# Probability times values of the prompt's attention, from fp32 products to split fp32r products

## The chip, the cores and the metric

One core of a Trainium2 chip runs the whole kernel. The metric is the device time of one execution in microseconds (us); lower is better.

## The reference

A step of one transformer layer in fp32, for a prompt of 1024 rows and for 8 sample rows that attend over 4096 cached positions each. The part that the change touches is the attention of the prompt (8 heads of 64 dims, F the running sum of the forget gates):

```python
s = jnp.einsum('bqhd,bkhd->bhqk', q_blk, k) * scale
s = s + (F_blk[..., :, None] - Fh[..., None, :])
s = jnp.where(kpos[None, :] <= qpos[:, None], s, NEG_INF)
p = jax.nn.softmax(s, axis=-1)
return jnp.einsum('bhqk,bkhd->bqhd', p.astype(v.dtype), v)
```

Around it stand the projection of x to q, k, v, forget gates and pooling inputs, a pooling mixer, the output projection `w_o`, a layer norm, a gated feed-forward network of 2816 hidden units and a second layer norm. k and v of the prompt are outputs too.

## The kernel before, in words

Most products keep fp32 precision by splitting each operand in two fp32r parts (high: a rounded copy by ScalarE; low: the operand less its high part, by VectorE or GpSimd) and adding three fp32r products (high-high, high-low, low-high). XH, XL hold x so; WH, WL a weight tile.

The stage of the change is a loop over 64 slots x = 0 to 63 (plus two that drain it), written out for every engine in the same order. Slot x has pair of heads p = x // 16, s = x % 16, head s // 8 of the pair and query block i = s % 8 (128 rows). Because of the causal mask, block i has (i + 1) x 128 keys, so the eight slots of a head grow from 128 to 1024 columns. In slot x:

- TensorE computes the scores of x into S (two PSUM banks, one buffer, L1232 and L1236), then, in some slots, a turn of the pair's values (`vn`, s = 1), of its keys (`kn`, s = 11) or of the pair before (`ct`, s = 2), then a chunk of the projection of later tiles (L1180, 128 x 344), the turns of the exponentials of x - 1 (i + 1 transposes, L1193) into TB, a second chunk, and at the end probability times values of x - 2 (`weighted_values`, L1239 to L1249). The chunks of a pair are shared out over its slots by `product_steps`, more to slots with small i.
- VectorE adds the row bias, scales and takes the minimum of scores (L1694), into L. That frees S. Then come splits of the next keys and queries (L1580, L1586), reductions of the sample's keys (L1603, 32 of them in slots 9 to 48), for even x - 1 the copy of TB to PT (L1737), the reciprocal of the row sums (L1741), and the output of x - 2, scaled by it, into AO (L1755).
- ScalarE takes the exponential of x with its row sums (L972), keeps the projection's products (L877), for odd x - 1 copies TB to PT (L991), and makes high parts (L887, L894).
- GpSimd multiplies sample keys by their query (L755) and makes low parts of weights (L764).
- SP issues the loads: two cached pages to one of KE = 4 key slots each time (`early_keys`), row biases, weights.

PT has two buffers of fp32. In `weighted_values` the probabilities are stationary (128 keys x 128 rows) and the values move (64 columns); the 128 x 64 output has the rows in its partitions. So the finished outputs of a pair are gathered in AO and turned (`turn_pair`, L1251) to have the dims in the partitions, as the output projection wants them; ScalarE copies them to ACC (`keep_pair`, L909 to L915).

TB, OB and S are each used in a fixed order (`T`, `O`, `U`); every use waits until the use before was read. After the last slot: the turn of the last pair, the turns of the sample's columns (L1321), the last pooling mixer, the splits of attention and pooling (`cat_rows_hi`, L936, and L1633) and the output projection (L1370).

Of the kernel before, what the change touches and what calls it, by code (L numbers as in the profile page):

```python
# [51 lines left out]
KE = 4  # L52
# [158 lines left out]
def build(nc, t):  # L211
    ctx = ExitStack()
    with ctx:
# [13 lines left out]
        ACC = sb("ACC", [P, RT, D])  # L227
        AR = sb("AR", [P, 10 * D + 16])
# [22 lines left out]
        rinv = sb("rinv", [P, 2])  # L251
# [77 lines left out]
        PT = [AR[:, n * D:(n + 1) * D] for n in (2, 3)]  # L329
        NF = [AR[:, n * D:(n + 1) * D] for n in (4, 5)]  # L330
        AO = AR[:, 6 * D:7 * D]
        VST = AR[:, 8 * D:9 * D]
        KN = AR[:, 9 * D:10 * D]
        VN = [ACC[:, 5, :], AR[:, 7 * D:8 * D]]
# [26 lines left out]
        def window(g):  # L361

            return WIN_AT[g % 2]

# [34 lines left out]
        for x, p, s in slots():  # L399
# [3 lines left out]
            torder += [("ct", p - 1)] if s == 2 and p >= 1 else []  # L403
# [4 lines left out]
        T = numbered(torder + [("ct", PAIRS - 1), ("sn", 0), ("sn", 1), "un"] + [("x1", i) for i in range(RT)])  # L408
        O = numbered(["ft", "c", ("pv", 0), ("q", 0), ("pv", 1), ("pv", 2), ("q", 1)] + [("pv", x) for x in range(3, SLOTS)]
# [30 lines left out]
        kn_st, vn_st, e_done, inv_done = sem("kn_st"), sem("vn_st"), sem("e_done"), sem("inv_done")  # L440
        pads, u_win, u_tail, d_done = sem("pads"), sem("u_win"), sem("u_tail"), sem("d_done")
# [31 lines left out]
        def _(sp):  # L473
# [33 lines left out]
            def query_weights(p):  # L507
# [8 lines left out]
                sp.dma_start(KE_SLOTS[2 + p % 2], t["w_in"][3 * p]).then_inc(qw_ld[p % 2], 16)  # L516
# [325 lines left out]
        def _(act):  # L842
# [11 lines left out]
            def keep(n, m):  # L854
# [4 lines left out]
                elif 3 <= n < 3 * PAIRS:  # L859
# [5 lines left out]
                    elif p >= 2:  # L865
                        act.wait_ge(conv_lo, 6 * (p - 2) + 6)
                        act.wait_ge(tb_full, T["kn", p - 2] + 1)
                elif n >= 3 * PAIRS:
# [4 lines left out]
                    if g == 1:  # L873
                        act.wait_ge(ob_full, O["pv", SLOTS - STEPS - 1] + 1)
                        act.wait_ge(vn_st, 16 * (PAIRS - 1))
# [20 lines left out]
            def store_rows(kind, p):  # L896
                act.wait_ge(tb_free, T[kind, p] + 1)
                src, dst, stored = (KN, t["k_p"], kn_st) if kind == "kn" else (VN[p % 2], t["v_p"], vn_st)
# [10 lines left out]
            def keep_pair(p):  # L909
                act.wait_ge(tb_full, T["ct", p] + 1)  # L910
                if p == 0:
                    act.wait_ge(g_st, 16 * NB)
                elif p == 2:
                    act.wait_ge(k_red, EARLY)
                act.copy(ACC[:, p, :], TB).then_inc(tb_free, 1)  # L915
# [13 lines left out]
            def cat_rows_hi(half, k):  # L929
                act.wait_ge(pt_full, 3 * NWT)  # L930
                if k < PAIRS:
                    act.wait_ge(tb_free, T["ct", k] + 1)
# [35 lines left out]
            for x, p, s in slots():  # L968
# [6 lines left out]
                if s == 2 and p >= 1:  # L975
                    keep_pair(p - 1)
# [34 lines left out]
            for k in CATORDER[:3]:  # L1011
                cat_rows_hi(0, k)
            keep_pair(PAIRS - 1)
            for k in CATORDER[3:]:
# [1187 lines left out]
```

## Time and profile before

| what | value |
|---|---|
| median of 3 runs | 1400.32 us (1399.83 to 1400.73) |
| the profiled execution | 1399.55 us, its span 1397.7 us |
| TensorE, matmul | busy 96% |
| TensorE, weight load | busy 77% |
| VectorE, ScalarE, GpSimd | busy 49%, 26%, 39% |
| granted TensorE clock, mean | 0.989 of full |

A row of a view names the engine (PE TensorE, PEld its weight loads, DVE VectorE, ACT ScalarE, POOL GpSimd, SP SyncE), the line, the operation, and output and inputs by tile with their shapes. Times of a timeline are in us from the start of the span. The columns of a stretch are: from and to, its length, busy us and instructions of PE, PEld, DVE, ACT and POOL, the mean granted TensorE clock as a share of 2.4 GHz, the busy share of the DMA engines, and GB/s. A bracket tells how long the engine was idle before the instruction and whose work ended that. Matmuls of one group overlap, so a matmul's price is the distance between starts, not its duration.

### The profile page before, as it was taken

What the parts mean: (1) busy time and instruction counts of PE and PEld (TensorE: products, weight loads), DVE (VectorE), ACT (ScalarE), POOL (GpSimd) and SP (SyncE); (2) the same over time, 40 slices, a digit from 0 to 9 for tenths busy, and PEclk for the clock granted to TensorE, in tenths of its full rate; (3) what the DMA queues carried; (4) which work ended last, traced back from release to release, by engine and by line L of the source; (5) the groups of instructions that cost most, each with busy time, mean ns of one, the idle gap of its engine ahead of it and who ended that gap; (6) DMA issues with size and microseconds to landing.
All of it is one profiled execution on the core that took longest, in us unless ns stands there. A gap on an engine that the chain in (4) does not pass through costs nothing.

```text
span 1397.7 us, 21277 instructions
## 1 busy us (share of the span) xinstructions
PE 1343.1 (96%) x7605; PEld 1079.0 (77%) x7605; DVE 691.0 (49%) x1033; ACT 360.1 (26%) x527; POOL 548.8 (39%) x260
## 2 busy tenths in 40 slices
PE   7999999999989889999999999999999999999996
PEld 5889999999879887677777777777777776666665
DVE  4745665653556582554636354554634234311236
ACT  4524444443331332112111211121211202111025
POOL 1014554704100037665576747576662212021014
PEclk9999999999989999999999999999999999999998
DMA  7334453511125217777777777778685544566623
GB/s 267 97 122 143 142 172 112 160 45 50 46 86 219 95 50 224 258 247 240 226 252 249 262 245 232 241 225 268 199 282 179 186 146 168 197 253 257 256 92 121
DMA packets 111625, 255.55 MB, mean 183 GB/s; under 512 B 12832, under 2 KB 22945, under 8 KB 106136
## 3 DMA queue, kind: packets, MB, share of 16 engines
q1 hardware_dynamic: 102240, 247.53, 53.0%
q10 hardware_dynamic: 8320, 4.19, 1.1%
q0 software_dynamic: 960, 2.47, 0.5%
q8 instruction: 60, 0.98, 0.3%
q14 instruction: 45, 0.37, 0.1%
HBM read 244.25 MB, written 10.12 MB: 182 GB/s over the span
## 4 chain that ended last, share of the span: by engine, by line
PE 83%; DVE 6%; DMA 3%; issue 2%; ACT 2%; SPq 2%; POOL 1%; ACTq 0%; DVEq 0%; POOLq 0%
PE PSM L1422 30%; PE PSM L1440 15%; PE PSM L1180 11%; PE PSM L1370 6%; PE PSM L1246 4%; PE PSM L1462 4%; PE PSM L1193 3%; PE PSM L1232 3%; PE PSM L1507 1%; PE PSM L1401 1%; SPq L477 1%; SPq L482 1%; PE PSM L1520 1%; DMA WR<-xT 1%; DMA WR<-w_in 1%
## 5 line engine op out<-in xcount | busy, mean ns | idle before, releaser
L815 POOL TENSOR_TENSOR WL<-WR,WH 128x1024 fp32r<-128x1024 f32 x55 | 131.8, 2398 | 429.7 <-ACT WH L1034 429.7
L755 POOL TENSOR_TENSOR AR<-AR,QB 128x1024 f32<-128x1024 f32 x96 | 232.4, 2438 | 98.2 <-DMA AR<-cache_k 85.7
L1422 PE MATMUL PSM<-XH,WH 128*128 128x512 f32 x672 | 215.7, 402 | 0.0
L1422 PE MATMUL PSM<-XH,WL 128*128 128x512 f32 x672 | 210.7, 394 | 0.0
L1422 PE MATMUL PSM<-XL,WH 128*128 128x512 f32 x672 | 210.7, 395 | 0.0
L1963 DVE TENSOR_TENSOR ACC<-ACC,PSM 128x512 f32<-128x512 f32 x160 | 108.8, 684 | 142.8 <-PE PSM L1440 142.6
L1422 PEld LDWEIGHTS PSM<-XH,WH 128*128 128x128 f32 x672 | 121.9, 188 | 53.3 <-issue 27.6
L1034 ACT CAST WH<-WR 128x1024 fp32r<-128x1024 f32 x55 | 57.5, 1047 | 367.9 <-PE PSM L1422 190.8
L1440 PE MATMUL PSM<-R 128*128 128x512 f32 x528 | 149.5, 391 | 0.0
L1422 PEld LDWEIGHTS PSM<-XH,WL 128*128 128x128 f32 x672 | 126.3, 188 | 29.9
L1422 PEld LDWEIGHTS PSM<-XL,WH 128*128 128x128 f32 x672 | 126.2, 188 | 29.6
L1440 PE MATMUL PSM<-WH,R 128*128 128x512 f32 x352 | 141.5, 402 | 3.8 <-DVE R L1954 3.8
L1603 DVE TENSOR_REDUCE AR<-AR 128x16 f32<-128x1024 f32 x80 | 96.8, 1211 | 87.8 <-POOL AR L755 87.8
L1180 PE MATMUL PSM<-XH,WH 128*128 128x344 f32 x384 | 133.8, 348 | 0.0
L1180 PE MATMUL PSM<-XH,WL 128*128 128x344 f32 x384 | 123.3, 321 | 0.0
L1180 PE MATMUL PSM<-XL,WH 128*128 128x344 f32 x384 | 123.2, 321 | 0.0
L1440 PEld LDWEIGHTS PSM<-R 128*128 128x128 f32 x528 | 99.5, 188 | 21.8
L1440 PEld LDWEIGHTS PSM<-WH,R 128*128 128x128 f32 x352 | 66.5, 189 | 32.6 <-issue 17.0
L972 ACT ACTIVATE AR<-AR,negm 128x128 f32<-128x128 f32 (+3 forms) x64 | 49.7, 777 | 154.5 <-DVE negm L1694 154.5
L1950 DVE TENSOR_TENSOR AR<-AR,PSM 128x1024 f32<-128x1024 f32 x22 | 26.8, 1220 | 113.4 <-PE PSM L1422 107.5
L1180 PEld LDWEIGHTS PSM<-XH,WH 128*128 128x128 f32 x384 | 73.2, 191 | 2.2 <-issue 1.1
L1180 PEld LDWEIGHTS PSM<-XL,WH 128*128 128x128 f32 x384 | 73.2, 191 | 0.7 <-issue 0.7
(258 smaller groups left out, 2149.7 us busy)
## 6 DMA issues: line engine op xcount, KB each, us to landing
AR<-cache_v SPq DMA_DIRECT2D x256, 256.0 KB, 3.4
AR<-cache_k SPq DMA_DIRECT2D x192, 256.0 KB, 3.5
AR<-ws SPq DMA_DIRECT2D x37, 1024.0 KB, 6.4
WR<-ffn SPq DMA_DIRECT2D x66, 512.0 KB, 5.0
WR<-w_in SPq DMA_DIRECT2D x20, 512.0 KB, 4.3
ACC<-cache_k SPq DMA_DIRECT2D x32, 256.0 KB, 2.9
WR<-cache_k SPq DMA_DIRECT2D x32, 256.0 KB, 3.0
WR<-w_o SPq DMA_DIRECT2D x5, 1024.0 KB, 4.9
```

The costliest lines, as they stand in the source:

```text
L755: pool.tensor_tensor(keys, keys, QB[:].rearrange("p (o n) -> p o n", o=1).to_broadcast([P, KP, AW]), ALU.mult).then_inc(k_mul, 1)
L815: pool.tensor_tensor(lo, WR[:, raw_weight(e), :], hi.bitcast(F32), ALU.subtract).then_inc(ffn_lo, 1)
L972: act.activation(L[x % 2][:, 0:w], L[x % 2][:, 0:w], ACT.Exp, scale=-1.0, bias=negm[:, x % 2:x % 2 + 1], accum_out=rsum[:, x % 2:x % 2 + 1 ...
L1034: act.copy(weight_slot(kind, f)[0], WR[:, raw_weight(e), :]).then_inc(ffn_hi, 1)
L1180: ins = pe.matmul(third(n, m), w[a][:, tile_slot(n), k * P:(k + 1) * P], x[b][:, k, m * TH:(m + 1) * TH], start=(k == 0 and (a, b) == PART ...
L1246: ins = pe.matmul(ob[:, 0:HD], PT[v % 2][:, kt * P:(kt + 1) * P], VN[p % 2][:, kt * P + hh * HD:kt * P + hh * HD + HD], start=(kt == 0), s ...
L1370: ins = pe.matmul(output_bank(n), (XH, XL)[a][:, k, i * P:(i + 1) * P], wo[b][k // 4][:, k % 4, :], start=(r == 0 and at == 0), stop=(r == ...
L1422: ins = pe.matmul(out[:, hc], (hi, lo)[a][:, k * P:(k + 1) * P], x[b][:, k, hc], start=(k == 0 and n == 0), stop=(k == KC - 1 and n == 2))
L1440: ins = pe.matmul(PSM[:, 2 + n % 4, :], R2[:, 2 * r + a, i * P:(i + 1) * P], w[b][:, half * HALF:(half + 1) * HALF], start=(r == 0 and m = ...
L1462: ins = pe.matmul(PSM[32 * j:32 * j + H, 6, :], PR[:, c * CH + j, :], VR[c % 2][:, j * AW:(j + 1) * AW], start=(c == 0), stop=last, skip_g ...
L1603: dve.tensor_reduce(out[:, c * KP:(c + 1) * KP, :].rearrange("p j h -> p (j h)"), keys.rearrange("p (a n) -> p a n", n=HD), AX.X, ALU.add) ...
L1963: dve.tensor_tensor(cols, cols, PSM[:, 2 + n % 4, :], ALU.add).then_inc(d_free, 1)
```

## The change

- Probabilities: ScalarE copies TB to the high half of PT, VectorE subtracts it for the low half, in every slot. PT has one buffer, as fp32r, with high and low part of a 128-key block side by side (256 columns).
- Values: ScalarE makes their high part and the fp32 copy that is stored, VectorE the low part. High and low dims of a head (64 + 64) are one stationary operand of 128.
- Each block of 128 keys is then one product, [V high | V low] stationary, [P high | P low] moving, and the output has dims in its partitions: V high x P high and V high x P low in partitions 0 to 63, V low x P high in 64 to 127. (V low x P low is computed there too and not used.)
- The inverse row sums are spread over 64 partitions by a transpose into the same bank. VectorE adds the three parts and multiplies, right to the pair's place in ACC (HOME). The turn of pairs, AO and `keep_pair` go.
- `weighted_values(x - 2)` stands right behind the scores of x, no longer at the slot's end, and VectorE's output of x - 2 right behind the key splits.
- KE goes from 4 to 3. HOME of pair 0 lies in a keys' buffer and is copied out by ScalarE in slot 18.

```diff
-KE = 4
+KE = 3
-        PT = [AR[:, n * D:(n + 1) * D] for n in (2, 3)]
+        PT = SPLIT[:, 2 * D:4 * D].rearrange("p (k a n) -> p k a n", k=RT, a=2)
+        VHL = SPLIT[:, 6 * D:8 * D].rearrange("p (k h a n) -> p k h a n", k=RT, h=2, a=2)
+        HOME = [ACC[:, 7, :], ACC[:, 1, :], ACC[:, 2, :], ACC[:, 3, :]]
...
             for i in range(HRT):
                 if i == 2:
-                    sp.wait_ge(tb_full, T["ct", PAIRS - 1] + 1)
-                    sp.wait_ge(vn_st, 16 * PAIRS)
+                    sp.wait_ge(ob_full, O["pv", SLOTS - 1] + 1)
...
+            def value_rows(p):
+                act.wait_ge(tb_full, T["vn", p] + 1)
+                if p >= 1:
+                    act.wait_ge(ob_full, O["pv", STEPS * p - 1] + 1)
+                    act.wait_ge(vn_st, 16 * p)
+                act.copy(VHL.rearrange("p k h a n -> p (k h) a n")[:, :, 0, :], TB.rearrange("p (k n) -> p k n", n=HD))
+                act.copy(VN, TB).then_inc(vn_kept, 1)
...
                 v = x - 1
-                if 0 <= v < SLOTS and v % 2:
-                    w = (v % RT + 1) * P
+                if 0 <= v < SLOTS:
+                    n = v % RT + 1
                     act.wait_ge(tb_full, T["t", v] + 1)
-                    if v >= 2:
-                        act.wait_ge(ob_full, O["pv", v - 2] + 1)
-                    act.copy(PT[1][:, 0:w], TB[:, 0:w]).then_inc(tb_free, 1)
+                    if v >= 1:
+                        act.wait_ge(ob_full, O["pv", v - 1] + 1)
+                    act.copy(PT[:, 0:n, 0, :], TB[:, 0:n * P].rearrange("p (k n) -> p k n", n=P)).then_inc(pt_hi, 1)
...
             def weighted_values(v):
+                claim_ob(O["pv", v])
+                pe.wait_ge(inv_done, v + 1)
+                pe.transpose(OB[0:HD, 2 * P:3 * P], rinv[:, i, hh:hh + 1].to_broadcast([P, HD]), ident[:])
                 pe.wait_ge(tb_free, T["t", v] + 1)
                 pe.wait_ge(tb_free, T["vn", p] + 1)
                 for kt in range(i + 1):
-                    ins = pe.matmul(ob[:, 0:HD], PT[v % 2][:, kt * P:(kt + 1) * P],
-                                    VN[p % 2][:, kt * P + hh * HD:kt * P + hh * HD + HD],
-                                    start=(kt == 0), stop=(kt == i))
+                    ins = pe.matmul(OB[:, 0:2 * P], VHL[:, kt, hh].rearrange("p a n -> p (a n)"),
+                                    PT[:, kt].rearrange("p a n -> p (a n)"), start=(kt == 0), stop=(kt == i))
                 ins.then_inc(ob_full, 1)
-            def turn_pair(p):
-                claim_tb(T["ct", p])
-                pe.wait_ge(ob_free, O["pv", STEPS * p + STEPS - 1] + 1)
-                turn(lambda i: AO[:, i * P:(i + 1) * P]).then_inc(tb_full, 1)
...
             for x, p, s in slots():
                 if x < SLOTS:
                     scores(x, p, s)
+                if x >= 2:
+                    weighted_values(x - 2)
...
-                if x >= 2:
-                    weighted_values(x - 2)
...
+            def output_rows(v):
+                rows, dims = slice(i * P, (i + 1) * P), slice(64 * hh, 64 * hh + HD)
+                dve.wait_ge(ob_full, O["pv", v] + 1)
+                out = HOME[q][dims, rows]
+                link(dve.tensor_reduce(out, OB[0:HD, 0:2 * P].rearrange("p (a n) -> p n a", a=2), AX.X, ALU.add))
+                link(dve.tensor_tensor(out, out, OB[HD:P, 0:P], ALU.add))
+                dve.tensor_tensor(out, out, OB[0:HD, 2 * P:3 * P], ALU.mult).then_inc(ob_free, 1)
...
                 v = x - 1
                 if 0 <= v < SLOTS:
-                    if v % 2 == 0:
-                        dve.wait_ge(tb_full, T["t", v] + 1)
-                        dve.tensor_copy(PT[0][:, 0:w], TB[:, 0:w]).then_inc(tb_free, 1)
+                    dve.wait_ge(pt_hi, v + 1)
+                    dve.tensor_tensor(PT[:, 0:i + 1, 1, :], TB[:, 0:(i + 1) * P].rearrange("p (k n) -> p k n", n=P),
+                                      PT[:, 0:i + 1, 0, :].bitcast(F32), ALU.subtract).then_inc(tb_free, 1)
                     dve.wait_ge(e_done, v + 1)
-                    dve.reciprocal(rinv[:, v % 2:v % 2 + 1], rsum[:, v % 2:v % 2 + 1]).then_inc(inv_done, 1)
+                    dve.reciprocal(rinv[:, i, hh:hh + 1], rsum[:, v % 2:v % 2 + 1]).then_inc(inv_done, 1)
...
-                    dve.tensor_scalar(AO[:, i * P + hh * HD:i * P + hh * HD + HD], OB[:, 0:HD],
-                                      rinv[:, v % 2:v % 2 + 1], None, ALU.mult).then_inc(ob_free, 1)
```

## Rows read from the trace of the kernel before

**Rows 1.** The page: busy time and share of the span.

```profile
PE 1343.1 (96%) x7605; PEld 1079.0 (77%) x7605; DVE 691.0 (49%) x1033; ACT 360.1 (26%) x527; POOL 548.8 (39%) x260
```

**Rows 2.** Busy time by stretch, slots 8 to 15.

```profile
98.20:134.30 36.10, 35.38 (x257) 34.46 (x257) 20.32 (x44) 16.16 (x31) 14.77 (x8) 1.00 0.61 197
```

**Rows 3.** Chain of waits, pieces in order: start us, us, what.

```profile
136.38 1.06 PE PSM L1246 x10
...
143.82 0.87 PE PSM L1193 x8
...
153.90 1.73 PE PSM L1246 x16
```

**Rows 4.** Timeline, VectorE's score passes L1694 of slots 10 to 19.

```profile
117.11 0.56 DVE L1694 CUSTOM_DVE_ANT_0 AR<-PSM,AR 128x384 f32<-128x384 f32 x1 [0.18 <-PE PSM L1236]
120.50 0.69 DVE L1694 CUSTOM_DVE_ANT_0 AR<-PSM,AR 128x512 f32<-128x512 f32 x1 [0.29 <-PE PSM L1236]
126.21 0.82 DVE L1694 CUSTOM_DVE_ANT_0 AR<-PSM,AR 128x640 f32<-128x640 f32 x1 [0.52 <-PE PSM L1236]
130.03 0.96 DVE L1694 CUSTOM_DVE_ANT_0 AR<-PSM,AR 128x768 f32<-128x768 f32 x1 [0.53 <-PE PSM L1236]
134.29 1.09 DVE L1694 CUSTOM_DVE_ANT_0 AR<-PSM,AR 128x896 f32<-128x896 f32 x1 [0.65 <-PE PSM L1236]
138.53 1.23 DVE L1694 CUSTOM_DVE_ANT_0 AR<-PSM,AR 128x1024 f32<-128x1024 f32 x1 [0.76 <-PE PSM L1236]
142.40 0.29 DVE L1694 CUSTOM_DVE_ANT_0 AR<-PSM,AR 128x128 f32<-128x128 f32 x1
148.02 0.42 DVE L1694 CUSTOM_DVE_ANT_0 AR<-PSM,AR 128x256 f32<-128x256 f32 x1
156.13 0.56 DVE L1694 CUSTOM_DVE_ANT_0 AR<-PSM,AR 128x384 f32<-128x384 f32 x1 [0.18 <-PE PSM L1236]
161.01 0.69 DVE L1694 CUSTOM_DVE_ANT_0 AR<-PSM,AR 128x512 f32<-128x512 f32 x1 [0.29 <-PE PSM L1236]
```

**Rows 5.** Timeline, TensorE's output projection, first and last of 34 products.

```profile
430.02 0.28 PE L1370 MATMUL PSM<-WH,XH 128*128 128x256 f32 x1
...
433.93 0.28 PE L1370 MATMUL PSM<-WL,XH 128*128 128x256 f32 x1
```

**Rows 6.** Timeline, last score pass and first turns of the sample's columns.

```profile
378.70 1.22 DVE L1694 CUSTOM_DVE_ANT_0 AR<-PSM,AR 128x1024 f32<-128x1024 f32 x1
...
389.91 1.86 PE L1321 MATMUL PSM<-ident_sb,SC 128*8 128x128 f32 x8 [1.19 <-ACT ACC L915]
```

**Rows 7.** VectorE, groups by line and form (count, busy us, mean ns, idle before).

```profile
L1755 DVE TENSOR_SCALAR AR<-PSM,rinv 128x64 f32<-128x64 f32 x64 | 18.2, 284 | 99.5 <-PE PSM L1246 99.0
L1810 DVE TENSOR_TENSOR XL<-PSM,XH 128x1024 fp32r<-128x1024 f32 x8 | 9.8, 1220 | 3.6 <-ACT XH L1042 3.5
L1822 DVE TENSOR_REDUCE mxp<-AR 128x8 f32<-128x256 f32 x5 | 3.2, 636 | 0.2
```

**Rows 8.** ScalarE, groups by line and form.

```profile
L972 ACT ACTIVATE AR<-AR,negm 128x1024 f32<-128x1024 f32 x8 | 9.2, 1152 | 23.3 <-DVE negm L1694 23.3
L991 ACT COPY AR<-PSM 128x1024 f32<-128x1024 f32 x8 | 8.1, 1015 | 8.8 <-PE PSM L1193 8.8
```

**Rows 9.** DMA issues: early keys, to landing.

```profile
ACC<-cache_k SPq DMA_DIRECT2D x32, 256.0 KB, 2.9
```

**Rows 10.** GpSimd, groups by line and form: the product of early keys.

```profile
L755 POOL TENSOR_TENSOR ACC<-ACC,QB 128x1024 f32<-128x1024 f32 x16 | 37.8, 2382 | 32.9 <-DVE R L1586 21.7 <-DMA QB<-q_d 10.8 <-DMA ACC<-cache_k 0.5
```

**Rows 11.** Busy time by stretch (columns as rows 2).

```profile
60.00:64.00 4.00, 2.33 (x15) 2.04 (x14) 2.15 (x2) 3.43 (x4) 0.00 (x0) 1.00 0.44 131
64.00:68.00 4.00, 3.52 (x20) 3.51 (x20) 3.96 (x8) 1.36 (x6) 0.00 (x0) 0.74 0.90 264
68.00:72.00 4.00, 3.26 (x18) 2.70 (x16) 3.40 (x6) 0.13 (x1) 0.00 (x0) 0.83 0.06 15
```

**Rows 12.** Timeline, a gap of TensorE in slot 49.

```profile
302.69 0.33 PE L1193 MATMUL PSM<-ident_sb,AR 128*128 128x128 f32 x1 [1.40 <-DVE AR L1729]
```

More of the change, by code:

```diff
@@ L227, in build @@
         ACC = sb("ACC", [P, RT, D])
+        with nc.sbuf_tensor("SPLIT", [P, 8 * D], F32R) as SPLIT:
+            pass
         AR = sb("AR", [P, 10 * D + 16])
@@ L407, in build @@
         U = numbered(order + [("w", 0)])
-        T = numbered(torder + [("ct", PAIRS - 1), ("sn", 0), ("sn", 1), "un"] + [("x1", i) for i in range(RT)])
-        O = numbered(["ft", "c", ("pv", 0), ("q", 0), ("pv", 1), ("pv", 2), ("q", 1)] + [("pv", x) for x in range(3, SLOTS)]
+        T = numbered(torder + [("sn", 0), ("sn", 1), "un"] + [("x1", i) for i in range(RT)])
+        O = numbered(["ft", ("pv", 0), "c", ("pv", 1), ("q", 0), ("pv", 2), ("pv", 3), ("q", 1)] + [("pv", x) for x in range(4, SLOTS)]
                     + ["sp", "sw"])
@@ L867, in keep @@
                         act.wait_ge(tb_full, T["kn", p - 2] + 1)
+                        if p == 2:
+                            act.wait_ge(home_done, 1)
                 elif n >= 3 * PAIRS:
@@ L896, in store_rows @@
             def store_rows(kind, p):
-                act.wait_ge(tb_free, T[kind, p] + 1)
-                src, dst, stored = (KN, t["k_p"], kn_st) if kind == "kn" else (VN[p % 2], t["v_p"], vn_st)
+                if kind == "kn":
+                    act.wait_ge(tb_free, T["kn", p] + 1)
+                else:
+                    act.wait_ge(vn_kept, p + 1)
+                src, dst, stored = (KN, t["k_p"], kn_st) if kind == "kn" else (VN, t["v_p"], vn_st)
                 act.dma_start(dst[:, p * P:(p + 1) * P].rearrange("(i q) n -> q i n", q=P),
@@ L907, in key_rows, with keep_home @@
                 store_rows("kn", p)
[L909 to L915, printed above, removed]
+            def value_rows(p):
[5 more added lines that the diff above has]
+                act.copy(VN, TB).then_inc(vn_kept, 1)
+            def keep_home(p):
+                act.wait_ge(ob_free, O["pv", STEPS * p + STEPS - 1] + 1)
+                act.wait_ge(g_st, 16 * NB)
+                act.copy(ACC[:, p, :], HOME[p]).then_inc(home_done, 1)
             def output_hi(m):
@@ L974, in _ @@
                                    ).then_inc(e_done, 1)
-                if s == 2 and p >= 1:
-                    keep_pair(p - 1)
+                if s == 1 and p < PAIRS:
+                    value_rows(p)
+                if s == 2 and p == 1:
+                    keep_home(p - 1)
                 if s == 3 and p < PAIRS:
@@ L1009, in _ @@
                     output_hi(0)
[L1011 to L1014, printed above, removed]
+            for k in CATORDER:
                 cat_rows_hi(0, k)
@@ L1294, in _ @@
                     turn(lambda i: VST[:, i * P:(i + 1) * P]).then_inc(tb_full, 1)
-                if s == 2 and p >= 1:
-                    turn_pair(p - 1)
                 if s == 11 and p + 1 < PAIRS:
@@ L1704, in _ @@
                     key_lo(p, 1, 1)
+                if x >= 2:
+                    output_rows(x - 2)
                 for n in range(EARLY):
```

65 lines of the change are left out of this document (30 added, 35 removed).

## The prediction

> **What bounds the kernel now.** I read the page's busy shares first: TensorE is busy 96% of the span [rows 1]. The change touches the attention of the prompt, slots 0 to 63, some 64 to 386 us; so the next view is the busy time by stretch. In eight slots of that stage TensorE works 35.4 of 36.1 us, VectorE 20.3, ScalarE 16.2 [rows 2]. The reader is to see that the stage is TensorE's, with 2% of slack, and that the other two have room on average. The chain of waits says the same from the other side: it runs over TensorE's products, turns and probability times values, hardly over anything else [rows 3]. That average is what the change will use up, so I then read the slots singly: the starts of VectorE's score pass give the length of each, 3.4 to 5.7 us apart from the one where a pair's values are turned [rows 4].
>
> **TensorE's bill.** Now a probability block times values is an fp32 product of 64 columns, two records each. Groups of 10 and 16 records take 1.06 and 1.73 us in the chain [rows 3], so a record is 0.112 us and a block 0.223. The new one is a single fp32r product of 256 columns; the output projection has these, 33 steps from 430.02 to 433.93 us, 0.1185 us each [rows 5]. So a block gets 0.105 us cheaper. There are 36 blocks a head, 288 in all. Of these, 267 lie ahead of the end of the stage: -28.0 us. By the Trainium skill (FP8 and Floating Point Precision, the precision list) true fp32 is four passes; four times 64 columns are the 256 that the new one moves, and by that rule alone this term would be nothing and the change a loss of over 20 us. The measured spacing of today's records already is the old price, so I take the rows.
>
> Added: one turn per output, 64, that spreads the inverse sums over the head's dims. Eight turns take 0.87 us [rows 3], so 0.11 each; 61 of them: +6.7. Removed: the turns of a pair. The slot that has one is 4.88 us long, its twin without one 3.39 [rows 4]; three times 1.49: -4.5. The copies out of TB that go with it are ScalarE's and had cover; the one that stays (home of pair 0) has it too.
>
> The end of the stage: from the last score pass to the first turn of the sample's columns are 11.2 us [rows 6]. New: pass 1.2, exponential 1.15, high part of 896 columns 0.9, low part 1.1, handing over 0.2; then values 0.95, turn 0.87, drain 0.25, high 1.0, low 1.2, values 1.05, which is 10.2 with 0.3 for handing over: -1.0. Sum of what TensorE saves: 28.0 - 6.7 + 4.5 + 1.0 = **26.8 us**.
>
> **What takes it back.** Each slot now hands one block row from engine to engine with no slot in between: VectorE's score pass of x, ScalarE's exponential of x, its copy of the high part of x-1 (behind that exponential in its queue), VectorE's low part of x-1, the reciprocal, and only then TensorE's values of x-1, which stand right behind the scores of x+1. Before, the values came at the end of slot x+1, a copy went to one engine alone, and PT had two buffers. VectorE's queue also waits there: the score pass of x+1 is behind the low part. Prices: pass 1.22 and exponential 1.15 for 1024 columns, ScalarE's copy from PSUM 1.02, some 0.12 less for each 128 fewer; a subtraction from PSUM is 1.22 for 1024 columns as the pass is, so 1.09 for 896 [rows 4, 7, 8].
>
> - Last slot of a head (i = 7): 1.22 + 1.15 + 0.90 + 1.09 + 0.15, with 0.2 for handing over: 4.7 us. TensorE's own work there is 3.87 now [rows 4], less six blocks (0.63) plus the turn (0.11): 3.35. It stands 1.3 us.
> - First slot of the next head (i = 0): eight turns come late in it. Values 0.94, chunk 1.41, turns 0.87, drain 0.25, high 1.02, low 1.22 and 0.1: 5.8 us against 5.62 - 0.73 + 0.11 = 5.0 [rows 4]. 0.75 us.
> - i = 6: 0.45, i = 5: 0.05, i = 4: 0.4. Here VectorE's own queue is the longer: pass, output, key reduction or split of 1.2, low part and reciprocal are 4.0 to 4.3 us against 3.6, 3.95 and 3.8.
>
> The output's cost on VectorE: it was one scaling, 0.28 us [rows 7]. It becomes a reduction of 128 pairs out of PSUM, an addition and a multiplication of 128 elements, linked. A 128-column pass is 0.29 [rows 4]. For the reduction of 256 elements the bounds are 0.42 (a 256-column pass) and 0.64 (a strided reduction of 256 in SBUF) [rows 4, 7]. I take 0.42, as it reads PSUM as the passes do; in all 1.05 us. By the Trainium skill (VectorE: DVE Perf Modes, the tier table) a reduction runs at one element a cycle whatever its source; by that it is the lower bound, and the upper one would add 0.22 us where VectorE's queue rules, some 5 us in all.
>
> That is 2.95 us in a head whose slots i = 4 to 7 all have a key reduction, 2.7 in one where they have not, 17.0 for heads 0 to 5. Slots 19 and 35 (i = 3, no turn) have two key reductions, and VectorE's queue comes to 4.75 us against some 3.8, the length of the slot after it [rows 4]: +1.8. In the last pair TensorE has a tile more to work on, so only its i = 7 and i = 0 stand: +1.2. Values of a pair: TB is held by ScalarE's two copies of 1.0 and VectorE's subtraction instead of one copy; key splits hide all but 0.3 each: +0.8. Together **20.8 us**.
>
> Key slots 4 to 3: free. A load is asked for three reductions ahead, at least two slots or 8 us, and needs 3 us of landing [rows 9] and GpSimd's 2.4 us [rows 10]. Its cover gone, a reduction holds VectorE's queue and the next score pass. The entry loads, row biases and query weights on SP keep their places; the two x rows at the end wait for the last values instead of the pair's turn, earlier, and stay ahead of the output weights. Extra waits of ScalarE (values' store, home) are met long before.
>
> 26.8 - 20.8 = 6.0 us gained. The profiled execution was 1399.55 us, its span 1397.7; so its counterpart is 1393.6. The median of the runs is 0.8 us above the profiled one: **1394.3 us**.
>
> **Rivals.**
> - A: the hand-over is mostly covered. If the waits are met before TensorE comes to them, only the saving of 26.8 counts, less some 5 us for i = 7 alone: 1400.3 - 22 = 1378. For it: the averages [rows 2]. Against: the values stand in order in TensorE's queue, so a wait there can't be caught up. Chance 0.2.
> - B: the work only moves. TensorE's saving and the standing are equal within what can be told: 1400. Chance 0.18.
> - C, slower: the hand-over is dearer than its durations. It is five instructions on two engines; 0.3 us more in i = 4 to 7 and 0 of each of the six heads is 9 us, and the strided reduction at its upper bound 5 more: 1408. It decides from 0.2 us more per slot on. For it: each hand-over ends in a wait, such as the 0.5 to 0.8 us that VectorE waits for scores now [rows 4], and I allow only 0.2 to 0.3 for the latencies of four of them. Chance 0.13.
> - D, slower: the clock. TensorE's granted clock fell from 2.4 to 1.2 GHz behind a stretch where it was busy 2.33 of 4 us: the mean is 0.74 and 0.83 in the next two, which loses 0.26 + 0.17 of 4 us, 1.7 us. It did not fall behind a single gap of 1.4 us [rows 11, 12]. The new stands at i = 7 and i = 0 come two together; if each of eight heads cost as much, that is 13.6: 1408. The Trainium skill (TensorE: Matmul & The Clock Gate, HAM oscillation) tells of waits that recur with each round putting the engine back to half speed every time. Chance 0.07, since the stretches around stay over 80% busy.
>
> **How the numbers follow.** A measurement of this kernel can tell about 0.2%, 2.8 us, from nothing. My forecast (a gain of 3 to 13 us) has 0.42, and with A that is 0.62 for faster; 0.18 for the same; C and D 0.2 for slower. The range goes down to A, less its lower half, and up to the lower part of C and D: 1379 to 1405. The forecast's own range is 1387 to 1397.5.
>
> **What the profile will show.** 288 products of 256 columns about 0.118 us apart, 64 more turns, none of pairs. Between 100 and 280 us TensorE idle before the values, released by VectorE's low part or reciprocal: 1.3 us at i = 7, 0.75 at i = 0. VectorE busy some 75 us more in the stage (32 more passes of a low part or copy, 0.82 on average, 64 outputs of 1.05 for 0.28), ScalarE some 25 more. The stage ends 5 us earlier. I am wrong if TensorE never stands there (A), if the standing is in other places (a key load, TB), if the outputs take over 1.3 us, or if the clock row has dips in the stage that are not there now.

## The result, and the profile after

| what | before | after |
|---|---|---|
| median of 5 interleaved runs | 1400.73 us (1399.83 to 1406.21) | 1410.02 us (1407.16 to 1413.52) |
| the profiled execution, its span | 1399.55, 1397.7 us | 1409.63, 1407.8 us |
| granted TensorE clock, mean | 0.989 | 0.991 |

The ratio is 1.0069, with an interval of 1.0046 to 1.0092: the change is 0.7% slower. Forecast were 1394.3 us and a range up to 1405. The page of the changed kernel, its busy shares, against [rows 1]:

```profile
PE 1322.6 (94%) x7349; PEld 1053.7 (75%) x7349; DVE 760.1 (54%) x1193; ACT 384.4 (27%) x564; POOL 550.2 (39%) x260
```

TensorE is busy for less time in a longer span: the work did get cheaper, and standing ate it. Where it stands, by the waits of TensorE from 60 to 400 us (waited for in total, times, longest):

```profile
PE PSM L1259 <- DVE rinv L1766: 23.8, 29, 2.5
PE PSM L1207 <- DVE SPLIT L1756: 9.1, 4, 3.6
PE PSM L1283 <- DVE ACC L1709: 2.7, 2, 1.4
PE PSM L1246 <- DVE negm L1720: 2.1, 1, 2.1
PE PSM L1298 <- DVE ACC L1709: 1.5, 1, 1.5
```

L1259 is the turn of the inverse sums, the first instruction of the values' group; that wait was forecast. L1207 behind L1756 was forecast at next to nothing: the turn of x - 1 waits until the low part of a pair's *values* has freed TB. The last and the third, on an output (L1709), were not forecast at all. The one of L1246 is as long in the kernel before (2.1 us).

The starts of the score pass, as in [rows 4], cut the stage into slots. Their sums, in us:

| slots | before | after | difference |
|---|---|---|---|
| start to slot 0 | 64.13 | 63.66 | -0.5 |
| 0 to 8 (head 0) | 42.16 | 51.14 | +9.0 |
| 8 to 48 | 185.71 | 189.39 | +3.7 |
| 48 to 63 | 86.70 | 83.04 | -3.7 |
| pass of 63 to the start of the output projection | 23.83 | 22.80 | -1.0 |
| start of the output projection to the end | 995.2 | 997.8 | +2.6 |

So there are two findings: head 0 lost 9 us, and in all the slots behind it together (8 to 63: 272.4 us before and after) the change came out at nothing. For these, the busy time by stretch, before and then after, from the start of pass 8 to that of pass 63 (columns as in [rows 2]):

```profile
106.30:378.70 272.40, 263.96 (x1870) 253.31 (x1870) 152.79 (x314) 112.90 (x217) 116.59 (x58) 1.00 0.34 105
```

```profile
114.80:387.20 272.40, 246.67 (x1652) 231.17 (x1653) 212.36 (x454) 133.16 (x248) 117.33 (x58) 1.00 0.32 106
```

TensorE worked 17.3 us less (263.96 to 246.67) and stood 17.3 us more (8.4 to 25.7). VectorE's 59.6 us more are the added low parts and outputs.

The +2.6 us of the last row lie in stages that the change doesn't touch. Behind 546 us TensorE waited for cached values for 3.0 us, where it was 1.6 before (L1460, L1462):

```profile
PE PSM L1468 <- DMA AR<-cache_v: 1.5, 1, 1.5
PE PSM L1470 <- DMA AR<-cache_v: 1.5, 1, 1.5
```

Half of the 2.6 us is there; what moved these loads stays open. None of the ten experiments below touches this last stretch either, and in their profiles it takes 997.2 to 999.7 us (997.5 in e1, which is the kernel before but for its key slots). So a difference of 2 to 3 us there is no sure effect of the change, and the sums of slots tell more of an edit than a whole time does.

**Head 0.** It starts with its pipeline empty, and three things come together there. The first is the turn of the pair's values in slot 1. These are ScalarE's two copies and VectorE's subtraction, then what VectorE does next (starts, durations, and in brackets how long the engine had been idle and behind whom):

```profile
67.23 0.99 ACT L921 CAST SPLIT<-PSM 128x1024 fp32r<-128x1024 f32 x1
68.12 1.01 ACT L922 COPY ACC<-PSM 128x1024 f32<-128x1024 f32 x1
```

```profile
69.17 1.23 DVE L1756 TENSOR_TENSOR SPLIT<-PSM,SPLIT 128x1024 fp32r<-128x1024 f32 x1 [2.48 <-ACT ACC L922]
71.24 0.29 DVE L1763 TENSOR_TENSOR SPLIT<-PSM,SPLIT 128x128 fp32r<-128x128 f32 x1 [0.85 <-ACT SPLIT L1008]
71.52 2.27 DVE L1774 TENSOR_TENSOR_SCAN ACC<-ACC 128x1024 f32<-128x1024 f32 x1
74.19 0.56 DVE L1720 CUSTOM_DVE_ANT_0 AR<-PSM,AR 128x384 f32<-128x384 f32 x1 [0.19 <-PE PSM L1250]
```

TB is held from 67.23 to 70.40, three passes of the whole tile one behind the other, where it was one copy. VectorE stands for 2.48 us with nothing to do. Then it runs a scan of 2.27 us for the sample's gates, which ends at 73.79. The score pass behind it waits another 0.19 us, for TensorE's scores: here the scan itself holds nobody yet, but it has little room. TensorE's side:

```profile
70.45 0.46 PE L1207 MATMUL PSM<-ident_sb,AR 128*128 128x128 f32 x1 [3.58 <-DVE SPLIT L1756]
75.87 0.58 PE L1298 MATMUL PSM<-suftot,PR 128*128 128x8 f32 x4 [1.49 <-DVE ACC L1709]
82.97 3.66 PE L1283 MATMUL PSM<-WR,SC 128*8 128x128 f32 x32 [1.41 <-DVE ACC L1709]
```

The first is the turn that waits for TB. The second and the third show the second thing: these products write the bank OB, which is handed out in a fixed order. The change moved the values of x - 2 to the start of the slot and, in that order, from behind the products `c` (gates) and `q` (queries of the sample) to ahead of them (e2 below shows both orders). So `c` and `q` now wait for VectorE's output of a group that has just been issued. The third thing is the clock:

```profile
68.00:72.00 4.00, 1.55 (x6) 1.55 (x7) 1.98 (x4) 1.75 (x4) 0.00 (x0) 0.81 0.02 6
72.00:76.00 4.00, 2.51 (x13) 2.34 (x11) 3.43 (x7) 0.71 (x2) 0.00 (x0) 0.76 0.01 2
76.00:80.00 4.00, 4.00 (x20) 3.99 (x21) 2.76 (x4) 0.66 (x2) 0.00 (x0) 0.67 0.01 2
```

These are to be laid beside [rows 11]. Around the stretch with TensorE busy 1.55 of 4 us it is granted 0.81, 0.76 and 0.67, and 0.91 in the next. Part of each is at 1.2 GHz, half of full. Summed from 68 us on, (1 - clock) x 4 is 3.4 us; in [rows 11] it was 1.7.

### The profile page after: what moved, and what is told of

Same layout as the page of the kernel before. It is cut to its first block, busy times and chain, and to the rows that moved or that the text cites. A ratio compares the mean times of both kernels' runs of the same rounds, so it can differ in the third digit from the quotient of the medians.

```text
span 1407.8 us, 20899 instructions
## 1 busy us (share of the span) xinstructions
PE 1322.6 (94%) x7349; PEld 1053.7 (75%) x7349; DVE 760.1 (54%) x1193; ACT 384.4 (27%) x564; POOL 550.2 (39%) x260
## 4 chain that ended last, share of the span: by engine, by line
PE 73%; DVE 12%; issue 4%; DMA 3%; ACT 3%; POOL 2%; SPq 2%; ACTq 0%; DVEq 0%; POOLq 0%
PE PSM L1430 30%; PE PSM L1448 15%; PE PSM L1194 6%; PE PSM L1378 6%; PE PSM L1470 4%; PE PSM L1207 2%; PE PSM L1263 2%; PE PSM L1515 1%; PE PSM L1246 1%; DVE AR L1720 1%; PE PSM L1409 1%; DVE SPLIT L1763 1%; SPq L481 1%; SPq L486 1%; POOL WL L817 1%
```

## The experiments

All are the changed kernel with the edit shown, except e1. Ratios are to the kernel before, run beside each on the same chip. Sums of slots are in the table at the end of this section.

**e1: the key ring alone.** In the kernel before, only KE is changed, with its slot list and two issues of SP that follow from it.

```diff
-KE = 4
+KE = 3
-        KE_SLOTS = [ACC[:, 2, :], ACC[:, 3, :], WR[:, 2, :], WR[:, 1, :]]
+        KE_SLOTS = [ACC[:, 3, :], WR[:, 2, :], WR[:, 1, :]]
```

> The kernel before with three key slots in place of four, as the change has them, and nothing else of it. Theory O (order): the 10 us of the changed kernel come from where the values and outputs stand in the queues, not from the key ring, so this stays within 2 us of the kernel before (1400.7), and VectorE's reductions don't wait for GpSimd over 3 us in all. Rival K (key ring): GpSimd waits for key loads 27 us in the changed kernel where it was 0.5, so this should be 4 us or more above the kernel before, with VectorE's reductions standing.

1402.16 us, ratio 1.0004 (0.9988 to 1.0021). GpSimd waited for key loads for 30.1 us in the stage, where it was 1.0, but VectorE waited for GpSimd's sample products only 0.2 us in all of it. The ring is free, as forecast. All slots of its profile are within 0.3 us of before but two: 17 and 18 were 2.4 and 0.5 us longer, in a stretch partly at 1.2 GHz (0.78, 0.50 and 0.87 from 150 to 162 us) where the profile before has 1.00.

**e2: the place of values and output.** TensorE's values go behind the slot's first chunk and VectorE's output just ahead of the low part (but in s = 1), and the bank's order is that of the kernel before again.

```diff
-        O = numbered(["ft", ("pv", 0), "c", ("pv", 1), ("q", 0), ("pv", 2), ("pv", 3), ("q", 1)] + ...
+        O = numbered(["ft", "c", ("pv", 0), ("q", 0), ("pv", 1), ("pv", 2), ("q", 1)] + ...
-                if x >= 2:
+                if x >= 2 and s == 1:
                     weighted_values(x - 2)
...
+                if x >= 2 and s != 1:
+                    weighted_values(x - 2)
...
+                if x >= 2 and s != 1:
+                    output_rows(x - 2)
```

> The changed kernel with the values of x-2 behind the first chunk of projection work, not right behind the scores (but in slots with s = 1), and the output of x-2 just ahead of the low part of x-1 on VectorE; the two small products that use the same bank (c, queries) come ahead of them again. Theory O: the first chunk (0.5 to 1.4 us) covers the wait for the low part; the stands of TensorE before the values, some 24 us in all, fall below 10, and the waits of c and the queries (4 us in slots 2 to 5) go: 1396 to 1402. Rival V (VectorE's queue is full): the stand only moves to the scores or the turns, the time stays at 1408 to 1412.

1394.53 us, ratio 0.9949 (0.9932 to 0.9966): 15.5 us better than the change, by an edit that removes no work. The waits of TensorE from 60 to 400 us:

```profile
PE PSM L1259 <- DVE rinv L1770: 12.3, 14, 2.5
PE PSM L1207 <- DVE SPLIT L1758: 8.7, 4, 3.6
```

The wait before the values' group is halved (forecast was under 10 us), the one for TB is as it was, and those of `c` and the queries for an output, 4.2 us, are gone.

**e3: a shorter output.** Only the reduction of the three operations stays.

```diff
-                link(dve.tensor_reduce(out, OB[0:HD, 0:2 * P]..., AX.X, ALU.add))
-                link(dve.tensor_tensor(out, out, OB[HD:P, 0:P], ALU.add))
-                dve.tensor_tensor(out, out, OB[0:HD, 2 * P:3 * P], ALU.mult).then_inc(ob_free, 1)
+                dve.tensor_reduce(out, OB[0:HD, 0:2 * P]..., AX.X, ALU.add).then_inc(ob_free, 1)
```

> The changed kernel with only the first of the three VectorE instructions of each output (0.42 of 1.0 us): the addition of V low times P high and the division by the row sums are left out. Rival V: 0.6 us less in each of 64 slots frees up to 37 us of VectorE's queue; if that queue is what bounds, the time falls by 10 us or more, under 1400. Theory O: the hand-over pass, exponential, high part, low part runs beside the output and keeps its length, only the slots with a key reduction or a split and the waits of c and the queries (0.6 us each) gain: 1403 to 1407.

1405.15 us, ratio 1.0035 (1.0018 to 1.0053). This kernel leaves out the third part of the product and the division by the row sums. With 64 x 0.57 us less on VectorE (36.6 us) it is 4.9 us faster than the change and still slower than before: VectorE's sum of work is not what holds the stage. Of the gain 4.0 us lie in head 0 (51.14 to 47.19), where `c` and the queries wait for an output, and 1.5 in slots 8 to 63.

**e4: no low part of the probabilities.** From slot 8 on ScalarE's copy frees TB and VectorE makes no low part.

```diff
+                             ).then_inc(pt_hi if v < RT else tb_free, 1)
...
+                    if v < RT:
                         dve.wait_ge(pt_hi, v + 1)
                         dve.tensor_tensor(PT[:, 0:i + 1, 1, :], ..., ALU.subtract).then_inc(tb_free, 1)
```

> The changed kernel without the low part of the probabilities from slot 8 on (the products still move 256 columns, with the low parts that head 0 left behind); ScalarE frees TB. Theory O: the hand-over is shorter by the low part (1.1 to 1.2 us) where it binds, the last and first slot of each head; over seven heads some 12 to 15 us less: 1395 to 1399, and slots 0 to 7 stay as long as in the changed kernel (8 to 9 us longer than before). Rival V: the same VectorE work goes (42 us), so it can't be told from O by the time, but by place: all slots would gain, those with i = 1 to 3 too.

1394.19 us, ratio 0.994 (0.9921 to 0.9959), so 15.8 us by one link of the chain, with all of head 0's loss still in it (51.4 us for slots 0 to 7). It also takes work from VectorE in every slot, so the time alone tells nothing of the chain; the places do. Slots 15, 23, 31, 39 and 47, each the last of a head, get 0.8 to 1.0 us shorter, and most slots behind them 0.5 to 1.9, while of those with i = 1 to 3 none gains over 0.5 us and three get 0.6 to 1.2 longer. In slot 15 the chain is bare; VectorE's passes of slots 15 and 16 here, to be compared with those of the change below:

```profile
146.79 1.22 DVE L1721 CUSTOM_DVE_ANT_0 AR<-PSM,AR 128x1024 f32<-128x1024 f32 x1 [1.36 <-PE PSM L1251]
150.35 0.27 DVE L1721 CUSTOM_DVE_ANT_0 AR<-PSM,AR 128x128 f32<-128x128 f32 x1
```

That is 3.56 us, against 4.56 with the low part of 1.08 us: in this slot each microsecond of the chain is one of the kernel. The chain of the change, VectorE, ScalarE and TensorE in order of time:

```profile
147.76 1.23 DVE L1720 CUSTOM_DVE_ANT_0 AR<-PSM,AR 128x1024 f32<-128x1024 f32 x1
149.03 1.15 ACT L987 ACTIVATE AR<-AR,negm 128x1024 f32<-128x1024 f32 x1 [2.39 <-DVE negm L1720]
150.19 0.91 ACT L1008 CAST SPLIT<-PSM 128x896 fp32r<-128x896 f32 x1
151.25 1.08 DVE L1763 TENSOR_TENSOR SPLIT<-PSM,SPLIT 128x896 fp32r<-128x896 f32 x1
152.25 0.15 DVE L1766 RECIPROCAL rinv<-rsum 128x1 f32<-128x1 f32 x1
152.32 0.27 DVE L1720 CUSTOM_DVE_ANT_0 AR<-PSM,AR 128x128 f32<-128x128 f32 x1
152.55 0.27 PE L1259 MATMUL PSM<-ident_sb,rinv 128*64 128x128 f32 x1 [1.16 <-DVE rinv L1766]
```

**e7: e2's place in slots 2 to 7 alone**, with VectorE's output and the bank's order of e2. From slot 8 on as in the change.

```diff
-                if x >= 2 and s == 1:
+                if x >= 8:
                     weighted_values(x - 2)
...
-                if x >= 2 and s != 1:
+                if 2 <= x < 8:
                     weighted_values(x - 2)
```

> The changed kernel with the later place of values and outputs (as in e2_place) in slots 2 to 7 only. Theory O, two separate costs: slots 0 to 7 take 46.5 us as in e2_place (51.1 in the changed kernel), the slots from 8 on stay at the changed kernel's 282.4 us to slot 63; 1404 to 1407 in all. If a rival is right by which the first slots lose their time to something else than the bank's order (loads, clock), slots 0 to 7 stay at 51.

1406.59 us, ratio 1.0041 (1.0021 to 1.0062). Slots 0 to 7 take 46.60 instead of 51.14, and slots 8 to 63 within 1.1 us what they take in the change. So e2's gain is from both findings: 4.5 us in head 0, where the waits of `c` and the queries go, and the rest in the later heads. Place and order were moved together; what each gives alone was not tried.

**e6: TB freed after one copy.** ScalarE copies TB to VN and frees it; high and low part are made from VN.

```diff
-                act.copy(VHL...[:, :, 0, :], TB...)
-                act.copy(VN, TB).then_inc(vn_kept, 1)
+                act.copy(VN, TB).then_inc(tb_free, 1)
+                act.copy(VHL...[:, :, 0, :], VN...).then_inc(vn_hi, 1)
...
-                    dve.tensor_tensor(parts[:, :, 1, :], TB..., ALU.subtract).then_inc(tb_free, 1)
+                    dve.tensor_tensor(parts[:, :, 1, :], VN..., ALU.subtract).then_inc(vn_lo, 1)
```

> The changed kernel where ScalarE copies the turned values out of TB once, as fp32, and frees TB with that; the high part is then made from that copy, the low part too. Theory O: TB is held 1.0 us instead of 3.3; slot 1 goes from 7.9 to about 5.5 us, slots 17, 33 and 49 lose their waits of 1.8 us each as far as VectorE's queue lets them: 5 to 8 us less than the changed kernel, 1402 to 1405. Rival: the turn of slot 1 waits for the scan on VectorE, not for TB; then slot 1 stays over 7 us and the gain is under 3 us.

1410.11 us, ratio 1.0055 (1.0034 to 1.0077). A miss. The slots of the values' turn did get shorter (1: 7.92 to 6.91, 17: 7.89 to 6.68), and the pass of 63 starts 4.6 us earlier than in the change. But its profile is 2.6 us longer behind that pass, 1.5 of it behind the start of the output projection, where no edit reaches, and the median of the runs is that of the change. Taken by its runs alone the gain can't be told from nothing. In slot 2 TensorE now stands 3.4 us for a VectorE output that is queued behind the scan: with TB free, the scan was late next.

**e5: e2 and e6 together.** Its edit is the two diffs above; of ScalarE and TensorE:

```diff
+                act.copy(VN, TB).then_inc(tb_free, 1)
+                act.copy(VHL...[:, :, 0, :], VN...).then_inc(vn_hi, 1)
...
+                if x >= 2 and s != 1:
+                    weighted_values(x - 2)
```

> e2_place and e6_split together. If the two costs are separate, their gains add up: 1394.5 less 5 to 8, that is 1387 to 1390. If freeing TB early only uncovers VectorE's queue (rival V), under 3 us more than e2_place: 1392 to 1395.

1390.73 us, ratio 0.992 (0.9896 to 0.9945): 3.8 us better than e2, about what the slots of e6 had shown. The intervals of the two ratios overlap slightly; up to the pass of 63 the profile has 5.4 us less.

**e8: e2 with the chunks shared out anew**, more of the projection's chunks to the slots with large i.

```diff
-    share = [RT + 4 - s % RT for s in range(STEPS) for _ in range(2)]
+    share = [(8, 9, 10, 9, 9, 7, 7, 9)[s % RT] for s in range(STEPS) for _ in range(2)]
```

> e2_place with the projection work shared out over the eight slots of a head as 8, 9, 10, 9, 9, 7, 7, 9 in place of 12, 11, 10, 9, 8, 7, 6, 5. Theory O: the last slot of a head is 4.5 us long because pass, exponential, high and low part follow one another, while TensorE has 3.4 us of work there; with more of the projection put there the slot keeps its length and the first slots get shorter by the same: about 1 us a head, 1385 to 1389. Rival V: if VectorE's queue bounds the head as a whole, the time stays within 2 us of 1394.5.

1397.5 us, ratio 0.9974 (0.9955 to 0.9994): a miss, 3 us worse than e2. Slots 8 to 15 did get shorter (34.75 to 33.59), but two slots of the values' turn got longer: 17 takes 9.41 us, 33 8.92, both 7.88 in e2. TensorE waited 2.4 and 2.3 us around slot 17, where it was 1.2 and 1.9 in e2. Two stretches there, with TensorE busy 5.65 and 5.68 of 8 us, and the clock falling in the second:

```profile
144.00:152.00 8.00, 5.65 (x46) 5.46 (x45) 7.20 (x14) 6.70 (x11) 2.39 (x1) 1.00 0.68 227
152.00:160.00 8.00, 5.68 (x30) 5.39 (x29) 4.05 (x9) 2.64 (x4) 6.52 (x3) 0.79 0.08 33
```

The stretch from 224 to 232 us, in slot 33, has 0.79 as well; e2 keeps 1.00 around slot 17. Each is (1 - 0.79) x 8 = 1.7 us, so the clock alone can make up the 3 us.

**e9: e5 with the scan of slot 1 ahead of the values' low part**, where VectorE stands anyway.

```diff
+                if x == 1:
+                    suffix_scan(x)
...
-                if x < 2:
+                if x == 0:
...
```

> e5_place_split with VectorE's second scan of the sample's gates (2.3 us, slot 1) ahead of the low part of the values, so that it runs while ScalarE copies them. Theory O: slots 0 to 2 hold 4 to 5 us more than before because in slot 1 VectorE waits for ScalarE and then scans, with TensorE waiting for the scan's sums in slot 2; with the scan in the gap slots 1 and 2 take 14.0 less 2 us: about 1388.5 where e5_place_split gave 1390.7. If the half clock of these slots sets their length instead, under 1 us.

1383.36 us, ratio 0.9886 (0.9864 to 0.9909). Slot 1 takes 4.48 us instead of 7.92, slots 0 to 7 take 41.59. VectorE there:

```profile
65.30 0.42 DVE L1730 CUSTOM_DVE_ANT_0 AR<-PSM,AR 128x256 f32<-128x256 f32 x1
65.64 2.28 DVE L1699 TENSOR_TENSOR_SCAN ACC<-ACC 128x1024 f32<-128x1024 f32 x1
68.37 1.23 DVE L1768 TENSOR_TENSOR SPLIT<-ACC,SPLIT 128x1024 fp32r<-128x1024 f32 x1 [0.24 <-ACT SPLIT L923]
69.78 0.54 DVE L1730 CUSTOM_DVE_ANT_0 AR<-PSM,AR 128x384 f32<-128x384 f32 x1
```

The scan lies where VectorE had stood for ScalarE, and the score pass of slot 2 starts at 69.78, not 74.19. Against e5 slots 1 and 2 are 4.0 us shorter (14.01 to 10.01), twice the forecast. The clock came with them: it is 0.58 from 64 to 68 us and 1.00 in the three rows behind, where e5 has 0.61, 0.96, 0.89 and 0.68. By (1 - clock) x 4 that can be 1.7 us of the 4.0; no run has the one without the other.

**e10: e9 with the reciprocal ahead of the low part.**

```diff
+                    dve.wait_ge(e_done, v + 1)
+                    dve.reciprocal(rinv[:, i, hh:hh + 1], ...).then_inc(inv_done, 1)
                     dve.tensor_tensor(PT[:, 0:i + 1, 1, :], ..., ALU.subtract).then_inc(tb_free, 1)
-                    dve.wait_ge(e_done, v + 1)
-                    dve.reciprocal(rinv[:, i, hh:hh + 1], ...).then_inc(inv_done, 1)
```

> e9_scan with the reciprocal ahead of the low part of the probabilities, where VectorE waits for the high part anyway. Theory O: in slots where pass, exponential, high and low part bind (the last of each head, and those with i = 5 and 6) 0.1 us comes off each: 1 to 3 us less than e9_scan, and the last slot of a head takes 4.45 us instead of 4.55. Rival: TensorE is released by the low part alone and sits in longer work elsewhere: within 0.5 us of e9_scan.

1383.15 us, ratio 0.9874 (0.9852 to 0.9896): with e9 the fastest, 1.2% under the kernel before. Against e9 the runs tell no difference. The forecast named the last slot of a head, and slots 15, 31 and 47 keep their 4.54 to 4.55 us; TensorE's wait before the values is now mostly for the low part (7.2 us, and 2.4 for the reciprocal, where e9 had 12.3 for the reciprocal), as the rival said. Its page:

```profile
PE 1323.8 (96%) x7349; PEld 1053.1 (76%) x7349; DVE 761.3 (55%) x1193; ACT 382.0 (28%) x564; POOL 552.1 (40%) x260
```

Beside the page of the change this is the case in one line: the same count of instructions and the same work on each engine within 2.4 us, and a span 26 us shorter.

| slots | before | after | e2 | e4 | e6 | e5 | e8 | e9 | e10 |
|---|---|---|---|---|---|---|---|---|---|
| 0 to 8 | 42.16 | 51.14 | 46.48 | 51.41 | 50.18 | 45.63 | 48.06 | 41.59 | 41.47 |
| 8 to 16 | 36.11 | 37.52 | 34.75 | 35.55 | 37.54 | 35.07 | 33.59 | 34.67 | 34.41 |
| 16 to 24 | 38.69 | 38.18 | 36.99 | 38.06 | 37.46 | 36.21 | 39.00 | 35.99 | 35.66 |
| 24 to 32 | 36.11 | 37.15 | 35.24 | 34.15 | 37.11 | 35.25 | 37.22 | 36.28 | 35.01 |
| 32 to 40 | 38.70 | 38.15 | 37.20 | 34.96 | 37.47 | 35.12 | 38.60 | 35.17 | 35.00 |
| 40 to 48 | 36.10 | 38.39 | 35.41 | 35.18 | 38.39 | 35.53 | 33.99 | 35.48 | 35.15 |
| 48 to 56 | 44.83 | 43.30 | 41.59 | 40.60 | 41.36 | 39.95 | 42.84 | 39.95 | 39.69 |
| 56 to 63 | 41.87 | 39.74 | 38.75 | 39.81 | 39.77 | 38.77 | 38.76 | 38.78 | 38.63 |

## Why the prediction was wrong

It had the sign wrong: 6.0 us gained were forecast, and the profiled execution was 10.1 us longer. Two of its own signs of being wrong came, a standing for TB and dips of the clock (72 to 84 us) that were not there before. Sorted by slots, its own terms come to +0.9 us in head 0 (21 blocks and six turns -1.5, hand-over +2.2, values +0.2), -5.9 behind it (-24.3 and +18.4) and -1.0 at the end.

- **Head 0 was charged nothing of its own: the step that failed.** Measured +9.0, so 8.1 us were missed. The text let "key splits hide all but 0.3 each" of the values' extra passes over TB; in slot 1 there is no such work, and TensorE stood 3.58 us there. (By 0.3 for each of four pairs the term would be 1.2 and not 0.8, a slip of 0.4 that changes little.) VectorE's scan, of which the text has no word, stands behind it and became the next wait as soon as TB was free earlier (3.4 us in e6, 2.6 in e5). That the values were moved past `c` and `q` in the order of the bank was not costed either: 1.49 us, and 1.41 and 1.32 us for the two queries. Head 0 went from 51.14 to 46.48 us with place and order mended (e2), to 45.63 with TB freed early too (e5), and to 41.59 with the scan moved (e9), under the 42.16 of before and with as many instructions as the change: so this is shown. Rival D had the clock's mechanism, half speed behind a stretch with much standing, but not its place: it came in head 0 for 1.7 us more than before, and between slots 8 and 63 of the changed kernel the mean clock is 1.00. Of the 13.6 us that D charged, 11.9 did not come. The Trainium skill (TensorE: Matmul & The Clock Gate, HAM oscillation) has the engine fall back with each round of waits. In these slots the trace does not show that: 26 waits for the chain of up to 1.2 us, some four in each head of 36 to 43 us, and three of up to 1.9 us for TB left the clock at 1.00. In e8 the clock did fall, around waits of 2.3 and 2.4 us.
- **TensorE's bill was too high, for a reason of method: the second step that failed.** In the slots behind head 0 it saved 17.3 us where the terms said 24.3. These 7.0 us, less 1.1 of the next point, are the 5.9 missed there. The price per block was right, the price of a group's ends was left out. Before, and then after, one group of eight blocks and the instructions beside it:

```profile
114.72 1.89 PE L1246 MATMUL PSM<-ACC,AR 128*128 128x64 f32 x16
116.42 0.59 PE L1232 MATMUL PSM<-R 128*128 128x384 f32 x2
116.86 0.22 PE L1236 MATMUL PSM<-causalR,identR 128*128 128x128 f32 x1
```

```profile
120.01 0.22 PE L1250 MATMUL PSM<-causalR,identR 128*128 128x128 f32 x1
121.05 0.27 PE L1259 MATMUL PSM<-ident_sb,rinv 128*64 128x128 f32 x1 [0.81 <-DVE rinv L1766]
121.17 1.18 PE L1263 MATMUL PSM<-SPLIT 128*128 128x256 f32 x8
122.19 0.32 PE L1194 MATMUL PSM<-XH,WH 128*128 128x344 f32 x1
...
125.14 0.51 PE L1246 MATMUL PSM<-R 128*128 128x384 f32 x2
125.49 0.22 PE L1250 MATMUL PSM<-causalR,identR 128*128 128x128 f32 x1
125.55 0.27 PE L1259 MATMUL PSM<-ident_sb,rinv 128*64 128x128 f32 x1
```

  From start to start that is 1.70 and 1.02 us, 0.68 less, where 8 x 0.105 are 0.84. With seven blocks it is 1.48 and 0.91, with one 0.14 and 0.20: 0.16 us less saving in every group, whatever its size. The scores give 0.09 of it back (0.44 to 0.35 us); they no longer stand behind an fp32 product, but that this is the reason was not tried. 0.07 to 0.08 us in 55 groups are about 4 of the 7.0 us. Of the other 3, 2.9 are standing that counts as work: where a wait follows, the last score product (L1250) keeps TensorE busy until its end, 0.23 us in the lines above (1.04 less the 0.81 of the wait), and where none follows the next one starts 0.06 us behind it. Over the 55 slots the means are 0.24 us (25 times) and 0.13, which makes 2.9 us. The rows could have told: ten records at 0.112 are 1.12, and [rows 3] have 1.06. What the argument needed was the price of a group beside its neighbours, not a slope. By the Trainium skill (FP8 and Floating Point Precision, TensorE Precision Notes) true fp32 is four passes, and taken as a price that would leave no saving at all. The trace does not agree with it as a price: 0.68 us were saved in this group.
- **What takes it back was near in its sum behind head 0**: 18.4 forecast, TensorE stood 17.3 us more, and 20.2 with the 2.9 of the point above. Its parts were off both ways, so that some of this is luck. The last slot of a head takes 4.56 us (forecast 4.7), and e4 shows that it is the chain. The first takes 6.03 (5.8). In slots 24 and 40 the second key reduction stands behind the low part, ahead of the next score pass, and the slot takes 7.13 us where it was 5.63. The slot behind gives 1.4 of it back (5.19 to 3.82), so that the pair is 0.1 us longer. The prediction had such a cost in slots 19 and 35 only, and there it was 0.4 us (3.93 to 4.37) and not 0.9 each. Slot 24:

```profile
195.31 1.23 DVE L1763 TENSOR_TENSOR SPLIT<-PSM,SPLIT 128x1024 fp32r<-128x1024 f32 x1 [1.16 <-ACT SPLIT L1008]
196.52 1.20 DVE L1611 TENSOR_REDUCE PR<-WR 128x16 f32<-128x1024 f32 x1
197.63 0.42 DVE L1720 CUSTOM_DVE_ANT_0 AR<-PSM,AR 128x256 f32<-128x256 f32 x1
```

- **Prices on VectorE held.** The three operations of an output in the changed kernel (count, busy, mean ns, idle before):

```profile
L1707 DVE TENSOR_REDUCE ACC<-PSM 64x128 f32<-64x256 f32 x64 | 26.5, 415 | 9.7 <-PE PSM L1263 8.5
L1708 DVE TENSOR_TENSOR ACC<-ACC,PSM 64x128 f32<-64x128 f32 x64 | 18.6, 291 | 2.2
L1709 DVE TENSOR_TENSOR ACC<-ACC,PSM 64x128 f32<-64x128 f32 x64 | 18.0, 281 | 2.2
```

  They sum to 0.99 us against 1.05. The reduction is at the lower of its two bounds: 0.415 us for 256 elements, the price of a 256-column pass. The Trainium skill's tier table (VectorE: DVE Perf Modes) has a reduction at one element a cycle, by which it was to be the lower bound, and the trace agrees with that bound. A low part of 896 columns takes 1.08 (1.09 forecast).
- **The end of the stage was right**: from the pass of 63 to the first turn of the sample's columns 10.37 us (forecast 10.2), 1.0 us less to the output projection:

```profile
387.23 1.22 DVE L1720 CUSTOM_DVE_ANT_0 AR<-PSM,AR 128x1024 f32<-128x1024 f32 x1
397.60 1.03 PE L1330 MATMUL PSM<-ident_sb,SC 128*8 128x128 f32 x8
410.03 0.36 PE L1378 MATMUL PSM<-WH,XH 128*128 128x256 f32 x1 [1.42 <-issue]
```

- **The key ring was right**: e1 costs nothing that its runs can tell.
- **Outside the stage** nothing was forecast. The profile has 0.5 us less ahead of it and 2.6 more behind it.

The misses of 8.1 and 5.9 us in the stage, with -0.5 and +2.6 outside, are 16.1, the distance from forecast to measurement. Of the rivals, A gave 1378 if the hand-over were covered. It was not, but e2, e5 and e9 cover half of it (23.8 to 12.3 us before the values) and come to 1383; with the order mended its mechanism holds in part. C put the price into the latencies of the chain; the chain had about the forecast length, so that C's time, 1408, was near by luck; so was D's.

**What stays open.** Whether e6 alone gains anything: its slots say 4.6 us, its runs 0, and what moves the stretch behind the output projection's start by up to 4.5 us from profile to profile (995.2 to 999.7) is not known. In e10 the last slots of heads still take 4.54 to 4.55 us (15, 31, 47) or 4.32 to 4.33 (7, 23, 39), against 3.9 before, by the chain; a second buffer for PT, which might let TensorE go on, was not tried.

## What to carry to other kernels

When a step is moved, list for each resource that is handed out in a fixed order (a PSUM bank, a queue, a turning tile) who stood behind it and who stands behind it now, and do so for the first round of the pipeline by itself: there the work that covers the wait in all later rounds isn't there yet. Price a group of matmuls from start to start together with its neighbours, and not by its slope times its count. And before a chain is made cheaper, try to move its consumer: placing TensorE's use half a slot later brought 15 us here, where cutting more than half of the output's work brought 5. Read such a stage by sums of its slots: the rest of the kernel moved by as much as some of the edits were worth.

## What the runs showed of the hardware that was not expected

- From start to start a group of fp32 products of 64 columns takes 0.14 us for one block (two records), 0.36 for two, 0.81 for four and 1.70 for eight, so 0.22 for each more, and the scores behind it take 0.09 us more than elsewhere. A group of fp32r products of 256 columns takes 0.20 for one, 0.31, 0.55 and 1.02 for two, four and eight, so 0.12 for each more. One alone is dearer in fp32r, eight are cheaper.
- TensorE was granted half its clock for a part of the stretch from 152 to 160 us in e8 (mean 0.79), behind one where it was busy 5.65 of 8 us. In e1 it fell behind a wait of 1.9 us in slot 17, and the kernel before kept its clock with the same work and a wait of 1.9 us in the same place. So a slot that is already loose can cost 2.4 us more in one kernel's profile and nothing in the next.
- The wait for cached values far behind the stage differed by 1.4 us (1.6 and 3.0) between two kernels that have the same instructions there.
